# The opening of a diffusion-layer kernel: order of the token turns, the modulation products and the first feed-forward products

## The edit

The tokens load first, straight behind the identity; the 1/rms is applied in place by VectorE, and TensorE turns each tile by plain transposes as it lands. The quarters leave PSUM unmodulated. A modulation load now holds one half of the features (512) for both vectors, shift and scale, so that eight loads give everything for the first half of the features; the weight groups 0 and 1 load between the two eights. The latent A11 products of groups 0 and 1, which read the first half of the features alone, stand between the two halves of the modulation product. T1, a difference of two quarters, is made from the unmodulated quarters and then takes the gain. Groups 0 and 1 run interleaved, group 0's sums of weights go to buffers of their own, and the later modulation work starts eight operations later and ends one group later.

```diff
-OPS = []
-for _g in range(NGRP):
-    OPS += [("A11", _g)] + ([("S4", _g - 1)] if _g else [])
-    OPS += [(_op, _g) for _op in ("A21", "A12", "A22", "S2", "S1", "S3")]
+
+OPS = [("A11", 0), ("A21", 0), ("A11", 1), ("A21", 1), ("A12", 0), ("A12", 1), ("A22", 0), ("S1", 0), ("S2", 0), ("A22", 1),
+       ("S3", 0), ("S1", 1), ("S4", 0), ("S2", 1), ("A11", 2), ("S3", 1), ("A21", 2), ("S4", 1)]
+for _g in range(2, NGRP):
+    OPS += [(_op, _g) for _op in ("A12", "A22", "S2", "S1", "S3")] if _g == 2 else []
+    if _g > 2:
+        OPS += [("A11", _g), ("S4", _g - 1)]
+        OPS += [(_op, _g) for _op in ("A21", "A12", "A22", "S2", "S1", "S3")]
...
-LATE_FROM = OP["A22", 0] + 1
-TURN_AT = {(2 + 2 * h if h < CTX_HALVES else 7 + h): h for h in range(NHALF)}
+LATE_FROM = 12
+TURN_AT = {(3 + 2 * h if h < CTX_HALVES else 8 + h): h for h in range(NHALF)}
...
-            sp.dma_start(rows[ROW_B:ROW_C, :], T["b_ada"].rearrange("(r n) -> r n", n=P)).then_inc(rows_in, 16)
-            for r, name in ((ROW_C, "c"), (ROW_CCTX, "c_ctx"), (ROW_G1, "g_ffn1"), (ROW_GM, "g_mix"), (ROW_G2, "g_ffn2")):
-                sp.dma_start(rows[r:r + KD, :], T[name].rearrange("(r n) -> r n", n=P)).then_inc(rows_in, 16)
-            sp.dma_start(ident[:, :], T["ident"]).then_inc(rows_in, 16)
-            for a in range(NEARLY * KD):
-                m, k = a // KD, a % KD
-                sp.dma_start(ada[a][:, :], T["w_ada"][k * P:(k + 1) * P, m * D:(m + 1) * D]).then_inc(wide_in[a // 2], 16)
...
+            sp.dma_start(ident[:, :], T["ident"]).then_inc(ident_in, 16)
+            for t in range(NKT):
+                sp.dma_start(x_in[:, t, :], rows_of(t)).then_inc(landed[t], 16)
+
+            def ada_load(a):
+
+                half, k = a // KD, a % KD
+                src = T["w_ada"][k * P:(k + 1) * P, 0:NEARLY * D].rearrange("p (m n) -> p m n", m=NEARLY)[:, :, half * NT:(half + 1) * NT]
+                sp.dma_start(ada[a][:, :].rearrange("p (m n) -> p m n", m=NEARLY), src).then_inc(ada_in[a], 16)
+
+            for a in range(KD):
+                ada_load(a)
             group_load(0)
-            for t in X_ORDER:
-                sp.dma_start(x_in[:, t, :], rows_of(t)).then_inc(landed[t], 16)
             group_load(1)
+            for a in range(KD, 2 * KD):
+                ada_load(a)
...
                 if op == "S1" and g + 2 < NGRP:
-                    sp.wait_ge(w_lo, OP["S4", g] + 1)
+                    if g == 0:
+                        sp.wait_ge(w_sum, 4)
+                    sp.wait_ge(w_lo, OP["S4" if g else "A22", g] + 1)
                     group_load(g + 2)
...
             def ada_mm(a):
 
-                m, k = a // KD, a % KD
-                pe.wait_ge(wide_in[a // 2], 32)
-                for half in range(2):
-                    mm = pe.matmul(ps[0:2, 2 * m + half, :], cond[:, k, :], ada[a][:, half * NT:(half + 1) * NT], start=(k == 0), stop=(k == KD - 1))
+                half, k = a // KD, a % KD
+                pe.wait_ge(ada_in[a], 16)
+                for m in range(NEARLY):
+                    mm = pe.matmul(ps[0:2, 4 + m, :], cond[:, k, :], ada[a][:, m * NT:(m + 1) * NT], start=(k == 0), stop=(k == KD - 1))
                 mm.then_inc(ada_used, 1)
 
...
-            pe.wait_ge(mod_set, 1)
-            for n, t in enumerate(X_ORDER[0:6]):
-
-                pe.wait_ge(tok_diag, n + 1)
+            for t in range(NKT):
+
+                pe.wait_ge(tok_diag, t + 1)
+                if t == NB:
+                    pe.wait_ge(rows_in, 6 * 16)
+                    pe.wait_ge(x_act, KH + 1)
+                    pe.transpose(ps[:, 4, 0:NROW], rows[:, :], ident[0:NROW, 0:NROW]).then_inc(cols_turned, 1)
                 for k in range(KD):
                     if t < NB:
-                        out, first, last = ps[:, k, t * P:(t + 1) * P], t == 0, t == 3
+                        out, last = ps[:, k, (t % 4) * P:(t % 4 + 1) * P], t % 4 == 3
+                        if t == 4:
+                            pe.wait_ge(*((x_act, k + 1) if k < KH else (x_dve, k - KH + 1)))
                     else:
                         z = (k % 2) * CTX + (t - NB) * P
-                        out, first, last = ps[:, 1 + k // 2, z:z + P], t == NB and k % 2 == 0, t == NKT - 1 and k % 2 == 1
-                        if first:
-                            pe.wait_ge(h_odd, min(k // 2 + 2, KD))
-                    mm = pe.matmul(out, x_in[:, t, k * P:(k + 1) * P], x_dgn[:, t, :], start=first, stop=True, skip_group_check=True)
+                        out, last = ps[:, k // 2, z:z + P], t == NKT - 1 and k % 2 == 1
+                        if t == NB and k % 2 == 0:
+                            pe.wait_ge(x_dve, KH + k // 2 + 1)
+                    mm = pe.transpose(out, x_in[:, t, k * P:(k + 1) * P], ident[:, :])
                     if last:
                         mm.then_inc(x_turned, 1)
+            pe.wait_ge(cond_set, 2)
+            pe.wait_ge(x_act, KD + 2)
+            for a in range(KD):
...
+            FIRST_PARTS = {"A22": (12, 13, 14, 15), "S2": (16,) * KH, "S3": (17,) * KH, "S4": (18,) * KH}
+
+            def operand_set(j):
+                pe.wait_ge(w_lo, j + 1)
+
+            pe.wait_ge(x_dve, KD + 2)
+            operand_set(OP["A11", 0])
+            latent(OP["A11", 0], (1, 2, 3, 4))
+            operand_set(OP["A11", 1])
+            latent(OP["A11", 1])
+            for a in range(KD, 2 * KD):
+                if a == KD:
+                    pe.wait_ge(row_out, 2)
+                ada_mm(a)
+            ada_turn(1)
+            pe.wait_ge(part_lo, 5)
+            for op, g in OPS[0:4]:
+                operand_set(OP[op, g])
+                context(OP[op, g]).then_inc(w_used, 1)
+            for g in range(2):
+                operand_set(OP["A12", g])
+                bank_free("A12", g)
+                latent(OP["A12", g], (7, 8, 9, 10))
+            pe.wait_ge(part_lo, 11)
+            for g in range(2):
+                context(OP["A12", g]).then_inc(w_used, 1)
+            operand_set(OP["A22", 0])
+            context(OP["A22", 0]).then_inc(ctx_first, 1)
+            latent(OP["A22", 0], FIRST_PARTS["A22"]).then_inc(w_used, 1)
+            operand_set(OP["A22", 1])
+            context(OP["A22", 1]).then_inc(ctx_first, 1)
...
+            def tile_root(t):
                 act.wait_ge(landed[t], 16)
                 act.activation(x_sq[:, :], x_in[:, t, :], ACT.Square, accum_out=x_ss[:, t:t + 1]).then_inc(tok_root, 1)
-                act.wait_ge(tok_root, 2 * n + 1)
+                act.wait_ge(tok_root, 2 * t + 1)
                 act.activation(x_rms[:, t:t + 1], x_ss[:, t:t + 1], ACT.Sqrt, bias=epsT[:, 0:1], scale=1.0 / D).then_inc(tok_root, 1)
...
+            act.wait_ge(cols_set, 1)
+            table_of(ACT.Sqrt)
+            for t in range(5):
+                tile_root(t)
+            for k in range(KH):
+                act.wait_ge(x_turned, k + 1)
+                act.activation(h11[:, k, :], ps[:, k, :], ACT.Copy).then_inc(x_act, 1)
+            for t in range(5, 9):
+                tile_root(t)
+            for k in range(KH):
+                act.wait_ge(x_turned, KD + KH + k + 1)
+                act.activation(h22[:, k, :], ps[:, KH + k, :], ACT.Copy).then_inc(x_act, 1)
+            tile_root(9)
+            for b in range(2):
+                act.wait_ge(x_turned, 2 * KD + b + 1)
+                act.activation(Cf[:, 2 * b:2 * b + 2, :], ps[:, b, :].rearrange("p (k n) -> p k n", k=2), ACT.Copy).then_inc(x_act, 1)
+            act.wait_ge(cols_set, 2)
+            for s, r in ((0, ROW_C), (1, ROW_CCTX)):
+                act.activation(cond[:, :, s], cols[:, r:r + KD], ACT.Silu).then_inc(cond_set, 1)
             row_copy(0)
-            for j in range(4):
+            high_of(0)
+            act.wait_ge(gain_set, 1)
+            for k in range(KH):
+                modulated(B11H[:, k, :], h11[:, k, :], k, 0).then_inc(part_hi, 1)
+            high_of(1)
+            high_of(2)
+            for k in range(KH):
+                modulated(Ch[:, k, :], Cf[:, k, :], k, 1).then_inc(part_hi, 1)
...
+            def part_high(dst, src, ready):
+
+                act.wait_ge(part_set, ready)
+                act.activation(dst, src, ACT.Copy).then_inc(part_hi, 1)
+
+            part_high(T1H[:, :, :], T1f[:, :, :], 12)
             row_copy(1)
...
+            def tile_scaled(t):
+                dve.wait_ge(tok_root, 2 * t + 2)
                 dve.reciprocal(x_rinv[:, t:t + 1], x_rms[:, t:t + 1]).then_inc(tok_inv, 1)
-                dve.wait_ge(tok_inv, n + 1)
-                dve.tensor_scalar(x_dgn[:, t, :], ident[:, :], x_rinv[:, t:t + 1], None, ALU.mult).then_inc(tok_diag, 1)
+                dve.wait_ge(tok_inv, t + 1)
+                dve.tensor_scalar(x_in[:, t, :], x_in[:, t, :], x_rinv[:, t:t + 1], None, ALU.mult).then_inc(tok_diag, 1)
 
             def modulated(dst, src, k, s):
...
+            dve.wait_ge(cols_turned, 1)
```

(191 more changed lines are left out.)

291 lines of the change are left out of this document (83 added, 208 removed).

## The computation

```python
def rms_norm(x, g): return x * rsqrt(mean(x * x, axis=-1) + 1e-6) * g
def adaln_norm(x, g, mod, base):
    return rms_norm(x, g) * (1.0 + mod_vec(mod, base + 1)) + mod_vec(mod, base)
def swiglu(h, w_in, w_out):
    hu = h @ w_in; a, u = hu[..., :2816], hu[..., 2816:]
    return (silu(a) * u) @ w_out

# x: 1024 tokens x 1024, ctx: 256 x 1024, all float32
mod_lat = silu(c) @ w_ada + b_ada        # 9 vectors of 1024
mod_ctx = silu(c_ctx) @ w_ada + b_ada
x   += 0.5 * gate * swiglu(adaln_norm(x,   g_ffn1, mod_lat, 0), w_ffn1_in, w_ffn1_out)
ctx += 0.5 * gate * swiglu(adaln_norm(ctx, g_ffn1, mod_ctx, 0), w_ffn1_in, w_ffn1_out)
... # then windowed attention and a Fourier mixer, the second feed-forward, the last norm
```

## Baseline

| what | value |
|---|---|
| time before, median of 3 runs | 1338.05 us (1335.53 to 1338.27) |
| the profiled execution's own time | 1345.83 us |
| its span, slowest core (core 3) | 1344.1 us (cores: 1324.3 to 1344.1) |
| TensorE matmuls busy | 1265.2 us, 94% of the span |
| VectorE, ScalarE, GpSimd busy | 788.5, 509.4, 188.7 us |
| TensorE in the chain of waits | 84% of the span |
| HBM read | 187.76 MB |

### Its profile

The page is one execution under the profiler, slowest core; times in us unless marked ns, Lnnn a source line. Parts: engine busy times, 40 slices in busy tenths (PEclk is TensorE's granted clock), DMA queues, the critical chain, the costliest instruction groups (busy, mean ns, idle before and its releaser), DMA issues.

```text
span 1344.1 us, 16418 instructions; the slowest of 8 cores (1324.3 to 1344.1 us)
## 1 busy us (share of the span) xinstructions
PE 1265.2 (94%) x6298; PEld 1055.9 (79%) x6298; DVE 788.5 (59%) x1067; ACT 509.4 (38%) x748; POOL 188.7 (14%) x119
## 2 busy tenths in 40 slices
PE   6776999999999999999989999999999998988997
PEld 1464888888888888888868888888887987866886
DVE  0467756756656566566443344435646746788875
ACT  0553222322222232222233223423544435667674
POOL 0123112211311221131100002001401100000000
PEclk9886999999999999999999999999888878998887
DMA  8701324324323545445176445544745723478994
GB/s 259 241 1 39 116 73 141 105 84 134 102 87 110 157 134 157 140 143 157 38 229 190 156 145 161 188 141 132 225 134 161 200 81 92 133 254 273 286 322 144
DMA packets 115506, 203.81 MB, mean 152 GB/s; under 512 B 8548, under 2 KB 54884, under 8 KB 115428
## 3 DMA queue, kind: packets, MB, share of 16 engines
q1 hardware_dynamic: 115396, 202.74, 47.7%
q0 software_dynamic: 32, 0.02, 0.0%
HBM read 187.76 MB, written 14.97 MB: 151 GB/s over the span
## 4 chain that ended last, share of the span: by engine, by line
PE 84%; DVE 7%; ACT 3%; issue 2%; DMA 2%; SPq 1%; DVEq 0%; ACTq 0%
PE ps L620 27%; PE ps L621 26%; PE ps L622 26%; DVE slo L1671 2%; DMA raw<-in_w_ffn_in_dram 2%; PE ps L730 1%; SPq L460 1%; PE ps L940 1%; ACT shi L1248 1%; DVE T4f L1438 0%; ACT x_sq L1093 0%; PE ps L809 0%; DVE x_dgn L1432 0%; DMA strip<-in_w_attn_branch_dram 0%; DVE nmax L1755 0%
## 5 line engine op out<-in xcount | busy, mean ns | idle before, releaser
L1088 ACT ACTIVATE w_high<-raw 128x512 fp32r<-128x512 f32 x176 | 110.3, 630 | 328.7 <-PE ps L622 202.1
L1421 DVE TENSOR_TENSOR w_low<-raw,w_high 128x512 fp32r<-128x512 f32 x176 | 139.3, 794 | 144.0 <-ACT w_high L1088 141.9
L1438 DVE TENSOR_TENSOR W2L<-w2raw,W2H 128x1024 fp32r<-128x1024 f32 x66 | 87.1, 1319 | 183.1 <-ACT W2H L1189 183.1
L620 PE MATMUL ps<-W2H,gH 128*128 128x512 f32 x440 | 176.1, 400 | 3.3 <-DVE gL L1438 3.3
L622 PE MATMUL ps<-W2H,gL 128*128 128x512 f32 x440 | 175.5, 399 | 0.0
L621 PE MATMUL ps<-W2L,gH 128*128 128x512 f32 x440 | 175.5, 399 | 0.0
L1671 DVE TENSOR_TENSOR slo<-strip,shi 128x1024 fp32r<-128x1024 f32 x118 | 144.5, 1256 | 28.3 <-ACT shi L1248 27.6
L1189 ACT ACTIVATE W2H<-w2raw 128x1024 fp32r<-128x1024 f32 x66 | 70.0, 1061 | 213.0 <-PE ps L622 203.0
L1248 ACT ACTIVATE shi<-strip 128x1024 fp32r<-128x1024 f32 x118 | 123.1, 1057 | 57.8 <-PE ps L622 35.8
L620 PE MATMUL ps<-Ch,w_high 128*128 128x256 f32 x352 | 100.7, 286 | 7.4 <-DVE Cl L1438 7.4
L620 PEld LDWEIGHTS ps<-W2H,gH 128*128 128x128 f32 x440 | 84.7, 192 | 22.5 <-DVE gL L1438 3.7
(11 more groups left out here) (314 smaller groups left out, 2744.5 us busy)
## 6 DMA issues: line engine op xcount, KB each, us to landing
w2raw<-in_w_ffn_out_dram SPq DMA_DIRECT2D x66, 512.0 KB, 4.1
late_w<-in_w_ada_dram SPq DMA_DIRECT2D x112, 256.0 KB, 2.8
raw<-in_w_ffn_in_dram SPq DMA_DIRECT2D x22, 1024.0 KB, 6.0
strip<-in_w_ffn_in_dram SPq DMA_DIRECT2D x44, 512.0 KB, 11.9
strip<-in_w_in_dram SPq DMA_DIRECT2D x32, 512.0 KB, 4.9
g_scr<-a SPq DMA_DIRECT2D x44, 256.0 KB, 2.1
graw<-g_scr SPq DMA_DIRECT2D x44, 256.0 KB, 2.7
strip<-in_w_ffn_out_dram SPq DMA_DIRECT2D x22, 512.0 KB, 13.0
```

The costliest lines, as they stand in the source:

```text
L620: pe.matmul(out, lh, rh, start=start, stop=False, skip_group_check=shared)
L1088: act.activation(w_high[j % SLOTS][:, :, :], block_of(op, g), ACT.Copy).then_inc(w_hi, 1)
L1421: dve.tensor_tensor(w_low[j % SLOTS][:, :, :], block_of(*OPS[j]), w_high[j % SLOTS][:, :, :].bitcast(F32), ALU.subtract).then_inc(w_lo, 1)
L1438: return dve.tensor_tensor(dst, a, b, ALU.subtract)
```

## Forecast, written ahead of the run

Loads and splits bound the opening, TensorE everything behind it; the opening's cost beyond products falls from 107 us to 68 us (58 plus about 10), a gain of 39 us: 1299 us, range 1285 to 1318 us at 8 in 10.

## Measured

Change in run time: -1.4%.

The changed kernel takes 1318.28 us (median of 4 runs, 1317.8 to 1324.05) against 1338.16 us before (4 runs): a ratio of 0.9864, 95% interval 0.9836 to 0.9892, so 20 us or 1.4% faster. The bottom of the forecast's range was 1285 us and its top 1318 us; the measured time lies just above the top.

The account below looks back on a forecast made before the run.

Parts of the forecast that it names:

- Behind the opening TensorE sets the time: From 140 us on TensorE is busy all its time at full clock; a microsecond won before that should reach the end.
- TensorE at full clock once it is dense: Behind the opening, from 140 us on, TensorE was taken as always busy at full clock; dense near 100 us after the change.
- the first half of the modulation lands at 35 us: Opening: modulation halves land at 35 and 55 us, A11 products run at about 42 to 48, second gain ready near 62.
- 68 us of the opening beyond its products: Opening cost beyond TensorE's products after the change: 58 us, plus about 10 us for half clock and GpSimd; before, 107 us.
- VectorE as the next to bind until 95 us: Opening, after 77 us: quarters, four-block splits of 2.29 us and weight splits keep VectorE full until about 95 us.
- its list as the way to a slower kernel: VectorE's longer serial list before the first S products holds TensorE idle past 150 us: about 1346 us; slower given 0.05.
- The tokens hidden under loads: Start of the opening: 5.2 MB of tokens land by about 22 us at 329 GB/s, with their turning hidden.

## Review

### Why the prediction was right in its direction and wrong in its size

The forecast was 39 us faster; measured are 20 us. The main cause of the measured outcome has two sides. The opening got shorter by 28 us at equal clock: the last small matmul of the later modulation, in group 21 of the first feed-forward, starts at 640 us instead of 669 on the cores that kept the full clock. And 13 us of that were lost again on six of the eight cores, which were granted a clock of 0.81 from about 80 to 240 us, in a stretch where the kernel before had 1.00 on all cores. With zero token operands in the first feed-forward, in both kernels, no core fell to 0.81 there, the place was reached at 637 to 641 us on all eight, and the two kernels were 31 us apart. That run, with the same instructions and other data, is what shows the loss.

The rest of the way from 28 - 13 = 15 us to 20 us lies behind that place: there a core needed 663 us before and 659 us after, on the mean, because the two slowest cores of the kernel before have a stretch at 0.81 of their own, from 960 to about 1110 us, and need 674 and 675 us there, where the other six need 656 to 663. That was read in one execution of 1345.8 us; how much of it is in the executions behind the 1338 us, which have no trace, is open.

Behind the opening TensorE sets the time, so a microsecond won there reaches the end: right. A pause of some 6 us ahead of the dense stretch, with its ramp at half clock, moved the same place back by 5 to 10 us.

TensorE at full clock once it is dense: this step failed first. The forecast took a row of 20 us, 140 to 160 us at clock 1.00, for all the time behind it and for the new kernel too, although the trace of the kernel before has 0.81 on its slowest core between 1000 and 1100 us. In the changed kernel a matmul took 0.26 us instead of 0.23 on six cores. Over 156 us that is 18 us (156 x 0.03 / 0.26); the cores at 1.00 in turn wait 4.6 us for VectorE between 80 and 140 us where those at 0.81 wait 0.3, which leaves about the 13 us seen.

"the first half of the modulation lands at 35 us and both A11 products run at about 42 to 48 us; the second half lands at 55 us and its gain is ready near 62 us": this step failed next. It priced the modulation product by its loads. But a half is 32 matmul passes of 512 columns, 0.43 us each, 13.9 us of TensorE at full clock. The first half began only at 31.1 us (ScalarE had its last token tile, the context copies and a 1.28 us table load ahead of the condition vector), ran its first 5 us at half clock and took 16.6 us; the A11 products ran from 52.5 to 61.2 us, the second half from 61.3 to 75.2 us, and the second gain was set at 77.1 us, 15 us later than forecast, though the loads were done by about 55 us, as forecast. The trace of the kernel before had shown this price: 44 passes in 21.79 us and 20 more behind them, 64 in 30.5 us, with no idle time inside either row. The forecast took it for a wait for loads:

```profile
33.37 8.74 PE L629 MATMUL ps<-ada,cond 128*2 128x512 f32 x20
```

The miss that is left at full clock, 39 forecast against 28, is put down to this step; no run isolates these 11 us. In the forecast's own terms, it left 68 us of the opening beyond its products (58, and 10 for half clock and GpSimd), where 107 - 28 = 79 us are left at full clock, an estimate; 30.5 us of TensorE in these are the modulation product. Moving the A11 products behind both halves did not win the 11 us back: VectorE reached the second row only at 72.3 us, and the cores at 1.00 came to the place in group 21 at 640.8 to 646.3 us instead of 639.7 and 641.1.

VectorE as the next to bind until 95 us, and its list as the way to a slower kernel: mostly absorbed. On a core at 1.00 TensorE's busy time between 80 and 140 us is 55.4 of 60 us. GpSimd slowed VectorE little: of the four-block splits, 2.29 us in the kernel before, that of T2 took 3.21 us and that of T3 2.28 us on the slowest core, both while GpSimd was working.

The tokens hidden under loads: right as a picture, small in worth. With the first half of the modulation put ahead of the tokens the same place in group 21 came 3 to 5 us later, on the mean of the cores at either clock.

Where the 28 us come from is read from the traces, and no run took the parts apart: up to 180 us TensorE idles 39.5 us before (core 4) and 27.5 us after (core 1), 12 us less; turning the tokens takes 14.3 us of TensorE instead of 23.3, 9 us less (a plain transpose takes 0.14 us, the matmul with a diagonal 0.23); the 7 us that are left are put down to the clock, which between 76 and 142 us is 0.80 before and 1.00 after on these cores. Turning by plain transposes, running groups 0 and 1 interleaved and starting the later modulation work later were not undone one at a time.

### What to carry to other kernels

Price a float32 product with two stationary columns by its passes on TensorE and not by its bytes: here each product of 512 moving columns ran as two passes of 0.43 us with two stationary columns, per moving column about what a pass of the float32 matmul with a 128-column diagonal took (0.11 us for 128), and in both kernels the modulation product was the longest piece of the opening. When a change makes TensorE dense earlier on all cores, do not carry the full clock over from one row of the kernel before; look at the granted clock of every core over the whole trace, before and after, and where some cores keep 1.00, read the worth of the change from those and the price of the clock from the others. To tell the clock from the order of work, run the same instructions on zero operands, in both kernels.

### What the runs showed of the hardware that was not expected

The granted clock has a third value under load. In the changed kernel it was 0.81 on cores 2 to 7 from about 81 us, some 5 us after the dense products began, and at 237 to 241 us it was over although TensorE stayed fully busy; cores 2, 3 and 6 were granted 0.50 for some 3 us in between, then all had 1.00. In the run with the A11 products behind the modulation only cores 6 and 7 had it in that part, after the pause none, with zero operands none. What decides which cores fall, and when, stays open. In every trace the cores went in pairs (0 and 1, 2 and 3, and so on).

The stretches are of like length wherever they begin. In the traces with real operands each one that began before 1000 us was over after 150 to 162 us: in the changed kernel from 81 to between 237 and 241 us, with the A11 products moved from 78 to 238 us (cores 6 and 7) and from 934 to about 1090 us (cores 0 to 3), after the pause from 668 to 830 us, with the modulation first from 86 to about 240 us and from 938 to 1090 us, in the kernel before from 960 to about 1110 us. Some have a few us at 0.50 inside them or at their end, and no core had two of them. From about 1200 us on most traces show another one. No run here tests why.

The Trainium skill, page "TensorE: Matmul & The Clock Gate", section "Seeing it yourself", names a peak-current limiter at 13/16 of the clock (81.2%) that depends on the data and leaves zero operands alone; the 0.81 and the run with zeros agree. The page also says that it takes the whole die and stays while the load lasts; here cores 0 and 1 kept 1.00 beside cores 2 and 3 of the same die at 0.81, and the stretch that began at 81 us ended under full load, so on these two points the traces decide against it.
